# Index scores of a sparse attention from stacked halves in two float32r passes, and a score ring of nine pieces

**Profiler page.** One profiled execution on the slowest core, in us unless ns is written; L12 is line 12 of the kernel. 1 busy time (PEld: TensorE's weight loads), 2 busy tenths in 40 slices (PEclk: granted clock), 3 DMA queues, 4 the chain that ended last, 5 costly groups with the idle time before them and its releaser, 6 DMA issues. The chain is left out here.

```text
span 6533.6 us, 79784 instructions
## 1 busy us (share of the span) xinstructions
PE 5883.1 (90%) x25717; PEld 3491.1 (53%) x25717; DVE 3718.7 (57%) x10807; ACT 2857.3 (44%) x6063; POOL 92.3 (1%) x172
## 2 busy tenths in 40 slices
PE   5999999999899997678888999999999999987998
PEld 2444444444466765445555555566666666743444
DVE  1111111111265554888889898888888888363554
ACT  1222222222254544445555666666666665421332
POOL 0000000000000000000000000000000000000000
PEclk8999999999899999789999999999999999988999
DMA  3111111111500002111100000000000000123443
GB/s 131 43 45 55 43 45 55 43 45 50 151 30 28 33 28 83 36 42 32 34 17 7 12 7 12 7 7 12 7 7 7 7 3 5 53 101 107 153 154 115
DMA packets 215253, 301.97 MB, mean 46 GB/s; under 512 B 38115, under 2 KB 169891, under 8 KB 213731
## 3 DMA queue, kind: packets, MB, share of 16 engines
q1 hardware_dynamic: 202514, 256.85, 12.3%
q0 software_dynamic: 12368, 40.71, 1.6%
HBM read 189.98 MB, written 120.08 MB: 47 GB/s over the span
## 5 line engine op out<-in xcount | busy, mean ns | idle before, releaser
L453 PE MATMUL t_zp<-t_w,t_xT 128*128 128x512 f32 (+1 forms) x3696 | 1444.4, 551 | 42.5 <-DVE t_w L406 42.5
L1008 PE MATMUL p_SC<-p_ikT,p_iq 128*128 128x512 f32 (+3 forms) x2272 | 1103.2, 590 | 251.2 <-DVE p_mc L1152 248.8
L453 PEld LDWEIGHTS t_zp<-t_w,t_xT 128*128 128x128 f32 x3696 | 662.9, 192 | 779.2 <-issue 736.4
L1035 PEld LDWEIGHTS p_OP<-p_bv,p_PT 128*128 128x128 f32 x6336 | 870.2, 198 | 387.5 <-issue 343.3
L1084 ACT ACTIVATE p_relu<-p_SC 128x512 f32<-128x512 f32 (+3 forms) x1136 | 629.7, 564 | 612.9 <-PE p_SC L1008 513.2
L999 PE MATMUL p_SC<-p_bkT,p_bq 128*128 128x512 f32 (+3 forms) x1728 | 847.6, 573 | 20.9 <-DVE p_mc L1152 20.6
L1008 PEld LDWEIGHTS p_SC<-p_ikT,p_iq 128*128 128x128 f32 x2272 | 418.0, 196 | 817.4 <-DVE p_mc L1152 462.5
L1035 PE MATMUL p_OP<-p_bv,p_PT 128*128 128x64 f32 x6336 | 835.4, 275 | 9.8 <-ACT p_PT L1075 9.7
L288 ACT ACTIVATE t_z<-t_zp,t_rstd 128x512 f32<-128x512 f32 (+1 forms) x231 | 146.6, 635 | 1312.1 <-PE t_zp L453 1312.1
L1075 ACT ACTIVATE p_PT<-p_TP 128x512 f32<-128x512 f32 (+3 forms) x864 | 485.1, 562 | 483.0 <-PE p_TP L1025 481.7
L1220 DVE TENSOR_SCALAR_CACHE_REDUCE p_Y<-p_X,p_col 128x1024 bf16<-128x1024 f32 (+7 forms) x624 | 686.2, 1104 | 1.8 <-issue 0.3
(11 more groups left out here) (254 smaller groups left out, 5403.0 us busy)
## 6 DMA issues: line engine op xcount, KB each, us to landing
scr_qkT<-t_qT SPq DMA_DIRECT2D x33, 960.0 KB, 3.7
scr_part<-w_o POOLq DMA_DIRECT2D x96, 198.0 KB, 2.2
f_part<-scr_part SPq DMA_DIRECT2D x32, 594.0 KB, 4.7
t_x<-in_x_prompt SPq DMA_DIRECT2D x32, 512.0 KB, 3.8
f_gate<-scr_gate SPq DMA_DIRECT2D x32, 512.0 KB, 7.8
f_x<-in_x_prompt SPq DMA_DIRECT2D x32, 512.0 KB, 3.5
out_y_p<-f_y POOLq DMA_DIRECT2D x32, 512.0 KB, 6.8
p_iq<-scr_qkT SPq DMA_DIRECT2D x120, 128.0 KB, 2.8
```

The lines of the kernel that those rows point to most:

```text
L453: mm = pe.matmul(zp[(NZ * p + c) % 2][:, 0:n], xT[:, p, k, :], w[:, k, a:a + n], start=(k == 0), stop=(k == KD - 1))
L1008: pe.matmul(bank(ring["I", t, k])[:, 0:w], iq[:, t % 2, h, :], ikT[:, 512 * c:512 * c + w], start=True, stop=True).then_inc(s_ready, 1)
L1035: mm = pe.matmul(OP[n % 2][:, 0:HD], PT[:, m % 2, b, :], bv[:, 4 * g + b, s * HD:(s + 1) * HD], start=(g == 0 and b == 0), stop=(last and ...
```

**Timings so far.**

| | before |
|---|---|
| time, median of 3 | 6540.11 us |
| profiled execution, its span | 6533.6 us |
| TensorE matmul busy | 5883.1 us (90%) |
| TensorE weight load busy | 3491.1 us (53%) |
| VectorE busy | 3718.7 us (57%) |
| ScalarE busy | 2857.3 us (44%) |
| DMA, mean | 46 GB/s |

**Computes.**

```python
def _dsa_attend(q, qi, wi, pos_q, k, v, ki, topk):            # topk = 256 for the prompt
    dots = einsum('nthd,nsd->ntsh', qi, ki) * IDX_DIM ** -0.5     # 8 index heads of 64
    score = einsum('ntsh,nth->nts', relu(dots), wi) * IDX_HEADS ** -0.5
    score = where(arange(L)[None, :] <= pos_q[:, None], score, -inf)
    _, sel = lax.top_k(score, topk)
    kg, vg = gather(k, sel), gather(v, sel)                       # 6 heads on 2 key heads
    s = einsum('ntkgd,ntjkd->ntkgj', qg, kg) * HEAD_DIM ** -0.5
    s = where(sel <= pos_q, s, -inf)
    return einsum('ntkgj,ntjkd->ntkgd', softmax(s), vg)

# whole step
aq, ak, av, ag, bq, bk, bv, iq, ik, iw, bg, cq, cg = split(rmsnorm(x) @ w_in)   # rope on the q, k parts
oa = dilated window attention(aq, ak, av);  ob = _dsa_attend(bq, iq, iw, pos, bk, bv, ik, 256)
oc = cross attention(cq, memory)
y = rmsnorm(x + [silu(ag) * oa | silu(bg) * ob | silu(cg) * oc] @ w_out)
```

**Change tried.** In the token projection the transposed index queries and index keys are also written as float32r. A rounding copy makes the high half, and a subtraction makes the low half (`split`). The queries get two separate blocks, high and low. The keys lie twice in the partitions, so partitions 0 to 63 keep the high half and partitions 64 to 127 get the low half. The 1152 columns go to a scratch tensor of their own, and the sparse stage loads the index operands from there. An index product is now two matmuls that add up in one bank: the low half of the queries, doubled over the partitions, and then the high half, each against the stacked key halves. The relu no longer halves. The fp32 table of ties is kept as it is. The score buffer `S` was three whole heads of 4096 columns; it becomes a ring of nine pieces of 1024 columns, and a piece is written when the transposes of its last user are done.

```diff
@@ -25,6 +25,7 @@
 BF16 = mybir.dt.bfloat16
 U16 = mybir.dt.uint16
 I32 = mybir.dt.int32
+F32R = mybir.dt.float32r
 ALU = mybir.AluOpType
 ACT = mybir.ActivationFunctionType
 AX = mybir.AxisListType
...
@@ -182,6 +185,7 @@
         cs = sb("cs", [P, 2, 2 * ROT])
         packed = sb("packed", [P, 2, 7, P])
         qT = sb("qT", [P, 2, TW])
+        halves = sb("halves", [P, 2, XW], F32R)
         xp = [ctx.enter_context(nc.psum_tensor(f"t_xp{i}", [P, 4, P], F32)) for i in range(2)]
         zp = [ctx.enter_context(nc.psum_tensor(f"t_zp{i}", [P, 512], F32)) for i in range(2)]
         tp = [ctx.enter_context(nc.psum_tensor(f"t_tp{i}", [P, 4, P], F32)) for i in range(2)]
...
@@ -230,6 +235,8 @@
                     sp.dma_start(dst, zz[:, c:c + n]).then_inc(z_stored[p], 16)
                 sp.wait_ge(qT_ready, 4 * (2 * u + p + 1))
                 sp.dma_start(scr["qkT"][bass.ts(t, P), :], qT[:, p, :]).then_inc(qT_stored[p], 16)
+                sp.wait_ge(halves_out, 2 * (2 * u + p + 1))
+                sp.dma_start(scr["halves"][bass.ts(t, P), :], halves[:, p, :].bitcast(F32)).then_inc(qT_stored[p], 16)
                 sp.wait_ge(gated, 2 * u + p + 1)
                 for dst, c, n in ((0, AG, 384), (384, BG, 384), (768, CG, 256)):
                     sp.dma_start(scr["gate"][at, dst:dst + n], z[:, p, c:c + n]).then_inc(z_stored[p], 16)
...
@@ -377,14 +384,26 @@
                 dve.tensor_scalar(z[:, p, IW:IW + 8], z[:, p, IW:IW + 8], IDX_SCALE, None, ALU.mult)\
                     .then_inc(roped, 1)

+            def split(u, p, src, i, high, low, low_src):
+
+                dve.tensor_copy(high, src).then_inc(high_out, 1)
+                dve.wait_ge(high_out, 2 * (2 * u + p) + i + 1)
+                same = high if i == 0 else high[HD:P, :]
+                dve.tensor_tensor(low, low_src, same, ALU.subtract).then_inc(halves_out, 1)
+
             def qT_out(u, p, start=False):
                 for i in range(4):
                     n = 4 if i < 3 else T_N - 12
                     dve.wait_ge(z_turned, 4 * (2 * u + p) + i + 1)
                     if i == 0 and not start:
-                        dve.wait_ge(qT_stored[p], 16 * u)
-                    dve.tensor_copy(qT[:, p, i * 512:i * 512 + n * P],
-                                    tp[i % 2][:, 0:n, :].rearrange("q a b -> q (a b)")).then_inc(qT_ready, 1)
+                        dve.wait_ge(qT_stored[p], 32 * u)
+                    turned = tp[i % 2][:, 0:n, :].rearrange("q a b -> q (a b)")
+                    if i == 0:
+                        split(u, p, turned, 0, halves[:, p, 0:4 * P], halves[:, p, 4 * P:8 * P], turned)
+                    if i == 3:
+                        both = halves[:, p, 8 * P:9 * P]
+                        split(u, p, turned[:, 2 * P:3 * P], 1, both, both[HD:P, :], turned[HD:P, 2 * P:3 * P])
+                    dve.tensor_copy(qT[:, p, i * 512:i * 512 + n * P], turned).then_inc(qT_ready, 1)

             def step(prev=None, prev_t=None, ahead=None, start=False, x_start=False):
                 if prev:
@@ -837,6 +856,18 @@
         n = len(pieces(t))
         first_step.append(first_step[-1] + 79 + SLOW_STEPS + (COUNTS + n if n > 1 else 0))

+    RING = 9
+
+    def home(n, c0, w):
+
+        at = c0 % PIECE
+        return (first_exp[n] + c0 // PIECE) % RING, slice(at, at + w)
+
+    free_after = {}
+    pieces_of = [(n, i) for n in range(NH) for i in range(first_exp[n + 1] - first_exp[n])]
+    for q, (n, i) in enumerate(pieces_of[:-RING]):
+        free_after[pieces_of[q + RING]] = first_chunk[n] + min(2 * i + 2, n_chunks(tile_of(n)))
+
     ring, ring_users = {}, []
     for n in range(NH + LOOK):
         for g in range(slots_of(n)):
@@ -860,9 +891,9 @@

         ikT, bkT, bv = sb("ikT", [P, SEQ]), sb("bkT", [P, SEQ]), sb("bv", [P, NT, P])
         ident, causal = sb("ident", [P, P]), sb("causal", [P, P])
-        iq, iw = sb("iq", [P, 2, 8, P]), sb("iw", [P, 2, 8])
+        iq, iw = sb("iq", [P, 2, 2, 8, P]), sb("iw", [P, 2, 8])
         bq = sb("bq", [P, 2, HEADS, P])
-        S = sb("S", [P, 3, SEQ])
+        S = sb("S", [P, RING, PIECE])
         X = sb("X", [P, 2, SEQ])
         Y = sb("Y", [P, SEQ])
         GE = Y[:, :].bitcast(BF16)[:, 0:SEQ]
...
@@ -911,11 +943,12 @@

             def index_queries(t):
                 p = t % 2
-                for a in range(2):
-                    for s in range(2):
-                        sp.dma_start(iq[a * HD:(a + 1) * HD, p, s:8:2, :],
-                                     qkT[t * P + s * HD:t * P + (s + 1) * HD, T_IQ * P:T_AQ * P]
-                                     .rearrange("p (s c) -> p s c", c=P)).then_inc(iq_in[p], 16)
+                for part in range(2):
+                    for a in range(2):
+                        for s in range(2):
+                            sp.dma_start(iq[a * HD:(a + 1) * HD, p, part, s:8:2, :],
+                                         scr["halves"][t * P + s * HD:t * P + (s + 1) * HD, 4 * P * part:4 * P * (part + 1)]
+                                         .rearrange("p (s c) -> p s c", c=P)).then_inc(iq_in[p], 16)
                 sp.dma_start(iw[:, p, :], scr["iw"][t * P:(t + 1) * P, :]).then_inc(iq_in[p], 16)

             def queries(t):
@@ -927,9 +960,9 @@

             def keys(g):
                 rows = slice(1024 * g, 1024 * (g + 1))
-                for dst, slot in ((ikT, T_IK), (bkT, T_BK)):
+                for dst, src, slot in ((ikT, scr["halves"], 8), (bkT, qkT, T_BK)):
                     sp.dma_start(dst[:, rows].rearrange("p (t c) -> p t c", c=P),
-                                 qkT[rows, slot * P:(slot + 1) * P].rearrange("(t p) c -> p t c", p=P))\
+                                 src[rows, slot * P:(slot + 1) * P].rearrange("(t p) c -> p t c", p=P))\
                         .then_inc(keys_in[g], 16)
                 sp.dma_start(bv[:, 8 * g:8 * g + 8, :], outs["dsa_v"][rows, :].rearrange("(t p) c -> p t c", p=P))\
                     .then_inc(keys_in[g], 16)
@@ -1002,11 +1035,14 @@
             def index(t, k):
                 h, big, c = index_items(t)[k]
                 if k == 0:
-                    pe.wait_ge(iq_in[t % 2], 80 * (t // 2))
+                    pe.wait_ge(iq_in[t % 2], IQ_IN * (t // 2))
                     pe.wait_ge(keys_in[t // 8], KEYS_IN[t // 8])
                 w = width(t, c)
-                pe.matmul(bank(ring["I", t, k])[:, 0:w], iq[:, t % 2, h, :], ikT[:, 512 * c:512 * c + w],
-                          start=True, stop=True).then_inc(s_ready, 1)
+                to, keys = bank(ring["I", t, k])[:, 0:w], ikT[:, 512 * c:512 * c + w].bitcast(F32R)
+
+
+                pe.matmul(to, iq[:, t % 2, 1, h, :].bitcast(F32R), keys, start=True, stop=False)
+                pe.matmul(to, iq[:, t % 2, 0, h, :].bitcast(F32R), keys, start=False, stop=True).then_inc(s_ready, 1)

             def count_undone(t):
                 to = bank(ring["U", t])
@@ -1021,8 +1057,8 @@
                 if m >= 2:
                     pe.wait_ge(pT_ready, m - 1)
                 for b in range(blocks(tile_of(n), g)):
-                    c0 = 512 * g + b * P
-                    mm = pe.transpose(TP[m % 2][:, b, :], S[:, n % 3, c0:c0 + P], ident[:, :])
+                    i, at = home(n, 512 * g + b * P, P)
+                    mm = pe.transpose(TP[m % 2][:, b, :], S[:, i, at], ident[:, :])
                 mm.then_inc(p_turned, 1)

             def values(n, g):
@@ -1064,7 +1100,8 @@
                     act.wait_ge(max_ready, n + 1)
                     if n >= 2:
                         act.wait_ge(inv_ready, n - 1)
-                act.activation(S[:, n % 3, a:b], S[:, n % 3, a:b], ACT.Exp, scale=-1.0, bias=negm[:, p:p + 1],
+                i, at = home(n, a, b - a)
+                act.activation(S[:, i, at], S[:, i, at], ACT.Exp, scale=-1.0, bias=negm[:, p:p + 1],
                                accum_out=lparts[:, p, big:big + 1]).then_inc(exp_done, 1)

             def pT_out(n, g):
@@ -1081,7 +1118,7 @@
                 if j >= 3:
                     act.wait_ge(idx_added, j - 2)
                 act.wait_ge(s_ready, r + 1)
-                act.activation(relu[:, j % 3, 512 * (c % 2):512 * (c % 2) + w], SC[r % 4][:, 0:w], ACT.Relu, scale=0.5)\
+                act.activation(relu[:, j % 3, 512 * (c % 2):512 * (c % 2) + w], SC[r % 4][:, 0:w], ACT.Relu)\
                     .then_inc(relu_done, 1)

             def statistic(t, i):
@@ -1145,11 +1182,12 @@
             def biased(n, g):
                 t, p = tile_of(n), n % 2
                 w, r = width(t, g), ring["B", n, g]
-                if g == 0 and n >= 3:
-                    dve.wait_ge(p_turned, first_chunk[n - 2])
+                if g % 2 == 0 and (n, g // 2) in free_after:
+                    dve.wait_ge(p_turned, free_after[n, g // 2])
                 dve.wait_ge(s_ready, r + 1)
                 cols = slice(512 * g, 512 * g + w)
```

(12 more changed lines are left out.)

**Forecast.** The prediction took TensorE as the tighter bound of the sparse stage, with VectorE's idle time capping the gain. From 6540 us, minus 200 us there, plus 45 us in the token stage, it forecast 6385 us, range 6280 to 6490.

**Effect.** Change in run time: +0.38%.

The kernel after the change takes 6560.24 us (median; 6550.81 to 6601.3), the kernel before beside it 6540.02 us. The ratio is 1.0038, interval 1.0020 to 1.0057: 13 to 37 us slower, where 155 us faster was forecast.

A forecast was written before the change was run, and what follows sets the result against it.

The forecast's parts named there:

- The price of the float32r products: Sparse stage: an index product falls from 971 ns to some 520 ns, taking about 510 us off TensorE over 1136 products.
- TensorE is the tighter one: Sparse stage, 2800 to 5600 us: TensorE, busy 2559 of 2800 us, limits more than VectorE, busy 2413 us.
- The 200 us from VectorE's idle time: Sparse stage: faster TensorE saves 200 us, a little over half of VectorE's 387 us idle time, taken as the cap.
- The token stage: 45 us forecast: Token stage: the split delays the first copy, so TensorE stands some 1.3 us longer per tile, 33 tiles, 45 us added.
- The ring of nine pieces: Score buffer in the sparse stage: should cost nothing, since TensorE's instruction order already ensures a piece is free when asked for.

**Why the prediction was wrong.**

The main cause: VectorE, not TensorE, set the sparse stage, before the change as well as after. 174 us more of VectorE work (a repeated index sum) lengthened that stage by 167 us in the kernel before and by 164 us in the kernel after. One float32r pass per product more or less, with the kernel after as the base, changed TensorE's busy time between 2800 and 5600 us by +122 and -129 us and the stage by +13.5 and -15.1 us. So the cheaper products, which took 262 us off TensorE's busy time in the stage, shortened it by only 50.5 us, and the split, on the path of the token stage, took 74 us.

- **The price of the float32r products was nearly right, the saving too large.** Some 520 ns per product was assumed; measured from start to start it is 0.47 us. But the old price of 971 ns was the length of overlapping records; from start to start it was 0.86 us. At most 443 us left TensorE, where 510 us was forecast.
- **The step that failed is "TensorE is the tighter one".** It was read from busy shares, 91% for TensorE and 86% for VectorE between 2800 and 5600 us. TensorE's busy time is modelled and overlaps. And the line of the index products, from which the prediction took their price, shows that TensorE already waited 248.8 us before them for VectorE to empty the score banks; the prediction said that each waits for the other, and gave this wait no weight. After the change it was 431.7 us.
- **The 200 us from VectorE's idle time were four times too many.** The forecast rightly took VectorE's idle time, 387 us between 2800 and 5600 us, as a cap, and gave a little over half of it to a faster TensorE. In that stretch VectorE's waits for relus and scores were 81.7 and 43.3 us, 125 us in all, and a faster TensorE doesn't end all of these. Over the whole stage the waits for relus fell from 82.4 to 42.9 us, while those for scores (103.8 and 100.2 us), for ScalarE's two statistics (96.5 and 100.3 us) and for the register read of the search (33.1 and 31.0 us) stayed. All idle time in front of the index sums fell from 89.6 to 49.1 us and in front of the score chunks from 165.2 to 156.4 us, 49.3 us together: this accounts for the 50.5 us.
- **The token stage: 45 us forecast, 74 us measured.** The forecast was that the transposes stand some 1.3 us longer per tile, because the split, a rounding copy and a subtraction, holds the first PSUM buffer (33 times 1.3 us are 43 us). This was right: TensorE's waits for the copies grew from 12.3 to 55.5 us, by 43.2 us. The term that was missing is TensorE's clock. Behind the longer pause (1.67 us instead of 0.43 us in a tile) the granted clock fell to 0.50 in every one of the 33 tiles, before in 13. The same transposes were busy for 114.3 us instead of 98.6 us, and the projection's matmuls for 1459.4 us instead of 1444.4 us, 31 us together. With the split made from the SBUF copy after the buffers were free, the pause was 0.43 us again, the low clock followed 13 turns, the period went back from 50.9 to 48.7 us, and the kernel took 6493.8 us, 0.7% less than before the change. So neither the added VectorE work nor the added store cost the time, only the held buffer and its consequence.
- **The ring of nine pieces cost nothing**, as forecast: score chunks waited 9.8 us for transposes before and 2.1 us after.
- **The lower clock of the sparse stage (0.97 to 0.92) is not the main cause.** With one pass fewer it fell further, to 0.89, and the kernel got 15 us faster; with one pass more it rose to 0.96, and the kernel got 21 us slower. It may explain why TensorE's busy time fell by 262 us and not by the 443 us; that was not tested.

VectorE does not set the very end of the stage. Of its 100.2 us of waits for scores, 58.1 us lie between 5600 and 5690 us, behind the last index product (5471 us): there TensorE is busy all the time and VectorE for 31.9 us. One wait of 19.3 us stands at the stage's start. Open is what a shorter end would give; this was not tried.

**What to carry to other kernels.**

Two engines near 90% busy don't tell which of them sets the time. Read what the idle time of each ends on, and who holds the shared ring: the engine that the other waits for longest is the one to suspect, and repeated work on each of the two shows which it is: here 94 to 96% of VectorE's reached the time, and at most 12% of TensorE's. What is added between a PSUM buffer's fill and its release stands on the path of an engine that waits for this buffer, even where it is added on an engine that is 13% busy (VectorE, 500 to 1500 us before the change); copy first, then work from the copy.

**What the runs showed of the hardware.**

- The rounding copy of 512 fp32 columns takes 0.69 us out of PSUM and 0.43 us out of SBUF; the two-operand subtraction takes 0.69 us from either. The Trainium skill, "VectorE: DVE Perf Modes", section Rules for kernel authors, advises copying PSUM to SBUF first where many operations follow, and the trace agrees for the rounding copy, not for the subtraction.
- Matmul records don't price a pass: the first float32r pass has a mean of 625 ns and the second 402 ns, while from start to start a pass takes 0.23 to 0.24 us.
- A pause of TensorE cost more than itself. In the turn of a tile TensorE stood for 1.98 us, worked for 1.1 us and stood again for 1.67 us; then the granted clock was 0.50 (1.2 GHz) for 3.2 us, and the 48 matmuls behind the turn took 21.63 us instead of 20.77 us. Where the second pause was 0.43 us, the clock stayed at 1.00 in 20 of 33 turns.
